# A fourth weight block per quarter of the first stage, and half of the gate sums during the output projection

## What was changed

Each quarter of the first stage takes a fourth block, that of the second query group. PSUM has no banks free to accumulate it over the quarters (banks 6 and 7 alternate with the sums), so the partial product of each of the first three quarters is copied to SBUF by ScalarE, and VectorE adds them; the last quarter's is added from PSUM. In a quarter, the four sums are now spread between the blocks. Gate groups 24 to 31 are loaded into the space of the hidden state (`hThi`, `hTlo`) once the query blocks have been done, and multiplied between blocks 30 and 34. The orders on ScalarE, VectorE and the transfer queues follow.

```diff
             def load_first_w(g):
-                load_w(g // 4, g % 4, block_src(w_qkv, g // 3, (NB, NB + 1, 0)[g % 3]), first=g < 4)
+                load_w(g // 4, g % 4, block_src(w_qkv, g // 4, (NB, 0, NB + 1, 1)[g % 4]), first=g < 4)
...
-                load_first_w(3 * c + 2)
+                load_first_w(4 * c + 2)
                 load_g(c + 1, 2)
-                load_mods(8 * c + 12, 2)
+                load_first_w(4 * c + 3)
                 load_g(c + 1, 3)
-                load_mods(8 * c + 14, 2)
-                load_first_w(3 * c + 3)
-                load_first_w(3 * c + 4)
+                load_mods(8 * c + 12, 4)
+                load_first_w(4 * c + 4)
+                load_first_w(4 * c + 5)
...
# ScalarE
+            def q1_part(c, b):
+                if b == 0:
+                    act.wait_ge(q1_pe, c + 1)
+                else:
+                    act.wait_ge(pe_done, 4 * c + 4)
+                A((q1a, q1b, q1c)[c][:, b], ps[:, 6 + c % 2], ACT.Copy).then_inc(q1_evac, 1)
...
             sums_out(0)
+            hi(0, 0)
             for c in range(4):
                 act.wait_ge(hf_done, c + 1)
                 A(hThi[:, 4 * c:4 * c + 4], nT[:, 4 * c:4 * c + 4], ACT.Copy).then_inc(hhi_done, 1)
-                for g in range(3 * c, 3 * c + 3):
-                    hi(g // 4, g % 4)
-                if c < 3:
-                    sums_out(c + 1)
+                hi(c, 1)
...
+                if c < 3:
+                    hi(c, 2)
+                    hi(c, 3)
+                    q1_part(c, 0)
+                    sums_out(c + 1)
+                    hi(c + 1, 0)
+                    q1_part(c, 1)
...
# VectorE
             for c in range(4):
                 modulate(c)
+                lo(c, 0, (0,))
                 h_lo(c)
-                lo_of(3 * c)
+                lo(c, 0, (1,))
...
# GpSimd's transfers
             def load_gate(p):
+                if p >= 24:
+                    if p < 28:
+                        pool.wait_ge(pe_done, p)
+                    else:
+                        pool.wait_ge(g_step, p - 3)
+                    pool.dma_start(glate[p % 4], mod_h[p // GP, p % GP]).then_inc(late_loaded[p % 4], 16)
+                    return
...
# TensorE, first stage
             for c in range(4):
                 pe.wait_ge(h_ready, c + 1)
-                for e in range(3):
-                    g = 3 * c + e
-                    if e < 2 or c == 3:
-                        project(g // 4, c, hThi, hTlo, 2 * e, half_done, slot=g % 4)
-                        if c < 3:
-                            sums(c + 1, (2 * e, 2 * e + 1))
-                    else:
-                        project(g // 4, c, hThi, hTlo, 2 * e, half_done, slot=g % 4, halves=(0,))
-                        columns(c + 1)
-                        project(g // 4, c, hThi, hTlo, 2 * e, half_done, slot=g % 4, halves=(1,))
+                project(c, c, hThi, hTlo, 0, half_done, slot=0)
+                if c < 3:
+                    sums(c + 1, (0,))
+                project(c, c, hThi, hTlo, 2, half_done, slot=1)
+                if c < 3:
+                    sums(c + 1, (1,))
+                    project(c, c, hThi, hTlo, 4, half_done, slot=2, halves=(0,))
+                    sums(c + 1, (2,))
+                    last_q(c, 0)
+                    sums(c + 1, (3,))
+                    project(c, c, hThi, hTlo, 4, half_done, slot=2, halves=(1,))
+                    columns(c + 1)
+                    last_q(c, 1)
...
# TensorE, output projection
             o_block(30)
+            gate_sums(24)
+            gate_sums(25)
             o_block(31)
+            gate_sums(26)
+            gate_sums(27)
...
             o_block(32)
+            columns(6, 4)
+            gate_sums(28)
+            gate_sums(29)
             o_block(33)
+            gate_sums(30)
+            gate_sums(31)
+            o_block(34)
+            columns(7, 5)
+            o_block(35)
             spread(diag1, 0, 4, 0)
-            o_block(34)
+            o_block(36, (0,))
+            o_block(37, (0,))
             pe.wait_ge(half_evac, 14)
             spread(diag1, 1, 6, 0)
```

More of the change, by code:

```diff
@@ L80, in build @@
         cb = sb("cb", [P, D])
-        hThi = sb("hThi", [P, KT, T], F32R)
-        hTlo = sb("hTlo", [P, KT, T], F32R)
+        glate = []
+        hT_parts = []
+        for name in ("hThi", "hTlo"):
+            hbase = (nc.sbuf_base + 31) // 32 * 32
+            hT_parts.append(sb(name, [P, KT, T], F32R))
+            glate += [nc.alloc_sbuf_tensor_at(f"{name}_g{e}", [P, GP * N], F32, offset=hbase + e * GP * N * 4)[:, :]
+                      for e in range(2)]
+        hThi, hTlo = hT_parts
         ident = sb("ident", [P, P])
@@ L124, in build @@
         qs = at("qs", 32, [P, HB, N])
+        qs0 = at("qs0", 70, [P, HB, N])
+        q1a, q1b, q1c = (at(f"q1{e}", kb, [P, HB, N]) for e, kb in (("a", 74), ("b", 32), ("c", 36)))
         qr = at("qr", 36, [P, HB, N])
@@ L165, in build @@
         gate_loaded = [sem(f"gate_loaded{s}") for s in range(2)]
+        late_loaded = [sem(f"late_loaded{s}") for s in range(4)]
         acc_step = sem("acc_step")
@@ L305, in _ @@
[L305 to L308, removed]
+                load_mods(8 * c + 12, 4)
+                load_first_w(4 * c + 4)
+                load_first_w(4 * c + 5)
+            load_first_w(14)
+            load_first_w(15)
+            load_mods(32, 2)
             load_block(16)
-            load_mods(38, 1)
+            load_mods(34, 1)
             load_block(17)
-            load_mods(39, 1)
+            load_mods(35, 2)
@@ L328, in _ @@
+            load_mods(40, 2)
+            load_block(23)
+            load_mods(42, 2)
+            load_block(24)
+            load_mods(44, 2)
+            load_block(25)
+            load_mods(46, 1)
+            load_block(26)
+            load_mods(47, 3)
+            load_block(27)
+            load_mods(50, 1)
+            load_block(28)
+            load_mods(51, 4)
+            load_block(29)
             load_mods(55, 2)
-            load_block(26)
+            load_block(30)
             load_mods(57, 2)
-            load_block(27)
@@ L332, in _ @@
[L332 to L338, removed]
             load_block(31)
-            load_mods(68, 1)
+            load_mods(59, 3)
             load_block(32)
-            load_mods(69, 2)
+            load_mods(62, 2)
             load_block(33)
+            load_mods(64, 3)
+            load_block(34)
+            load_mods(67, 4)
+            load_block(35)
@@ L356, in _ @@
             load_block(38)
+            load_mods(77, 2)
+            load_block(39)
             load_mods(79, 1)
-            for g in range(39, 48):
+            for g in range(40, 48):
                 load_block(g)
@@ L544, in evac_q @@
                 if b == 0:
-                    act.wait_ge(rope_c, i + 2)
-                half_ready(half_done, i + 4, 3 + i, b)
+                    act.wait_ge(rope_c, i + 1)
+                half_ready(half_done, i + 2, 2 + i, b)
                 A(qs[:, b], ps[:, b], ACT.Copy).then_inc(half_evac, 1)
[L549 to L561, removed]
-                else:
[L563 to L575, removed]
+            kqv_out(0, 0)
@@ new lines, in _ @@
+            kqv_out(0, 1)
+            hi_of(14)
+            kqv_out(1, 0)
+            kqv_out(1, 1)
+            hi_of(15)
+            kqv_out(2, 0)
+            kT_out()
+            kqv_out(2, 1)
+            act.wait_ge(half_evac, 6)
+            act.dma_start(vS[0:CHUNK], vr[CHUNK:P, 0]).then_inc(v_shift, 16)
+            act.dma_start(vS[CHUNK:P], vr[0:CHUNK, 1]).then_inc(v_shift, 16)
+            hi_of(16)
+            qT_out(0)
+            hi_of(17)
+            probs(0, 0)
+            probs(0, 1)
@@ new lines, in _ @@
+            hi_of(18)
+            normalise(0, 0)
+            normalise(0, 1)
+            hi_of(19)
+            pT_out(0)
+            qT_out(1)
+            oT_out(0)
+            evac_q(2, 0)
+            hi_of(20)
+            probs(1, 0)
+            evac_q(2, 1)
+            hi_of(21)
+            sums_out(4)
+            probs(1, 1)
+            hi_of(22)
+            normalise(1, 0)
+            normalise(1, 1)
+            hi_of(23)
+            pT_out(1)
+            qT_out(2)
+            oT_out(1)
@@ L577, in copy_y @@
+            hi_of(24)
+            probs(2, 0)
+            evac_q(3, 0)
+            sums_out(5)
+            probs(2, 1)
+            evac_q(3, 1)
+            hi_of(25)
+            normalise(2, 0)
+            normalise(2, 1)
+            hi_of(26)
             def copy_y(w, bank):
@@ L621, in _ @@
             hi_of(33)
-            copy_y(0, 6)
+            sums_out(6)
+            copy_y(0, 0)
             square_y(0)
             hi_of(34)
-            copy_y(1, 0)
-            grow_evac(0, 4, 0)
+            copy_y(1, 6)
             hi_of(35)
+            sums_out(7)
+            square_y(1)
+            act.wait_ge(g_step, 32)
```

(281 more changed lines are left out.)

123 lines of the change are left out of this document (34 added, 89 removed).

## The program it belongs to

```python
mod = silu(c) @ mod_w + mod_b                       # 2048 -> 6 * 2048
sh_m, sc_m, gt_m, sh_f, sc_f, gt_f = split(mod, 6)
h = rms_norm(x, g0) * (1 + sc_m) + sh_m
qkv = h @ w_qkv                                     # 2048 -> 2048 q, 512 k, 512 v
y = softmax_with_sinks(band(rope(q), rope(k))) @ v  # 32 query heads, 8 kv heads, chunks of 64
x = x + gt_m * rms_norm(y @ w_o, g1)
h = rms_norm(x, g2) * (1 + sc_f) + sh_f
gate, up = split(h @ w_in, 2)                       # 2048 -> 2 * 5632
x = x + gt_f * rms_norm((silu(gate) * up) @ w_out, g3)
```

## Baseline

| what | value |
|---|---|
| median of 3 runs | 1109.51 us (1107.82 to 1110.27) |
| profiled execution, own time | 1111.31 us |
| its span in the profile | 1109.5 us |
| TensorE matmuls busy | 1058.5 us, 95% |
| VectorE busy | 686.7 us, 62% |
| ScalarE busy | 484.6 us, 44% |
| bytes moved | 288.23 MB, mean 260 GB/s |
| wait of the projection matmuls for the low parts (`lo`), whole span | 20.2 us |

### Profiler output for the unedited kernel

One profiled execution on the slowest core, in us unless ns is written; L12 is line 12 of the kernel. 1 busy time (PEld: TensorE's weight loads), 2 busy tenths in 40 slices (PEclk: granted clock), 3 DMA queues, 4 the chain that ended last, 5 costly groups with the idle time before them and its releaser, 6 DMA issues.

```text
span 1109.5 us, 13579 instructions
## 1 busy us (share of the span) xinstructions
PE 1058.5 (95%) x4968; PEld 841.4 (76%) x4968; DVE 686.7 (62%) x874; ACT 484.6 (44%) x616; POOL 25.1 (2%) x35
## 2 busy tenths in 40 slices
PE   5788899999999999999999999999999999999996
PEld 2556575667788887888888888888888888888885
DVE  3677677868779787667676644444444544445556
ACT  4322246558756634434343343343433444444443
POOL 0000000000010000000000000000000000000001
PEclk9899899999999999999999999999999999999999
DMA  9999999987786596678777655555554555555542
GB/s 363 414 416 418 416 340 367 385 361 283 267 337 259 172 350 248 256 275 319 267 284 277 252 189 189 189 189 189 189 190 155 187 195 190 195 199 196 197 152 76
DMA packets 50599, 288.23 MB, mean 260 GB/s; under 512 B 6401, under 2 KB 6401, under 8 KB 23937
## 3 DMA queue, kind: packets, MB, share of 16 engines
q1 hardware_dynamic: 47090, 268.47, 64.8%
q0 software_dynamic: 2304, 16.78, 3.7%
q10 hardware_dynamic: 1168, 2.49, 0.7%
HBM read 285.36 MB, written 2.10 MB: 259 GB/s over the span
## 4 chain that ended last, share of the span: by engine, by line
PE 86%; DMA 6%; DVE 4%; ACT 2%; issue 1%; SPq 0%; POOL 0%; DVEq 0%; ACTq 0%; POOLq 0%
PE ps L1372 26%; PE ps L1374 26%; PE ps L1373 26%; DMA mraw<-in_mod_w 3%; DMA graw<-in_mod_h 3%; PE ps L1396 3%; DVE wlo L787 1%; PE ps L1430 1%; ACT whi L417 1%; DVE mraw L798 1%; PE ps L1406 1%; PE ps L1530 1%; PE ps L1512 1%; PE ps L1629 1%; DVE nT L838 1%
## 5 line engine op out<-in xcount | busy, mean ns | idle before, releaser
L787 DVE TENSOR_TENSOR wlo<-raw,whi 128x1024 fp32r<-128x1024 f32 x336 | 396.4, 1221 | 303.8 <-ACT whi L417 303.7
L1372 PE MATMUL ps<-whi,hThi 128*128 128x512 f32 x1232 | 488.9, 397 | 20.2 <-DVE wlo L787 20.2
L417 ACT ACTIVATE whi<-raw 128x2048 fp32r<-128x2048 f32 x168 | 321.4, 1915 | 397.4 <-PE ps L1374 381.6
L1373 PE MATMUL ps<-wlo,hThi 128*128 128x512 f32 x1232 | 483.6, 393 | 0.0
L1374 PE MATMUL ps<-whi,hTlo 128*128 128x512 f32 x1232 | 483.3, 392 | 0.0
L1372 PEld LDWEIGHTS ps<-whi,hThi 128*128 128x128 f32 x1232 | 233.4, 189 | 86.5 <-issue 39.0
L1374 PEld LDWEIGHTS ps<-whi,hTlo 128*128 128x128 f32 x1232 | 233.4, 189 | 49.1
L1373 PEld LDWEIGHTS ps<-wlo,hThi 128*128 128x128 f32 x1232 | 233.7, 190 | 47.2
L798 DVE CUSTOM_DVE_ANT_0 mraw<-mraw,cb,mbias 128x1024 f32<-128x1024 f32 x64 | 81.1, 1279 | 36.0 <-DMA mraw<-in_mod_w 35.7
L798 DVE CUSTOM_DVE_ANT_0 mraw<-mraw,cb,modT 128x1024 f32<-128x1024 f32 x64 | 81.5, 1282 | 20.5 <-DMA mraw<-in_mod_w 20.2
L1372 PE MATMUL ps<-whi,oThi 128*128 128x512 f32 x112 | 45.1, 403 | 0.0
(11 more groups left out here) (168 smaller groups left out, 525.8 us busy)
## 6 DMA issues: line engine op xcount, KB each, us to landing
raw<-in_w_in SPq DMA_DIRECT2D x88, 1024.0 KB, 4.8
mraw<-in_mod_w SPq DMA_DIRECT2D x128, 512.0 KB, 7.0
raw<-in_w_out SPq DMA_DIRECT2D x44, 1024.0 KB, 4.8
raw<-in_w_qkv SPq DMA_DIRECT2D x24, 1024.0 KB, 11.4
graw<-in_mod_h SPq DMA_DIRECT2D x16, 1024.0 KB, 15.2
graw<-in_mod_h POOLq DMA_DIRECT2D x16, 1024.0 KB, 9.0
raw<-in_w_o SPq DMA_DIRECT2D x16, 1024.0 KB, 5.6
x<-in_x ACTq DMA_DIRECT2D x2, 1024.0 KB, 8.4
```

Source lines behind the costliest of these rows:

```text
L417: A(split_of(q, s)[0], raw[:, s], ACT.Copy).then_inc(hi_done, 1)
L787: V.tensor_tensor(low[:, k], raw[:, s, k], high[:, k].bitcast(F32), ALU.subtract).then_inc(done, 1)
L1372: mm(dst, hi, high[:, n], start=start, stop=False)
L1373: mm(dst, hi, low[:, n], start=False, stop=False)
```

## Forecast, written ahead of the run

TensorE sets the end but waits for transfers in the first stage; 1109.5 - 26 - 1.9 + 14 + 1 = 1096.6, stated as 1096 us, 8 times in 10 between 1087 and 1105.

## On the chip

About level: a run takes 0.39% less time than it did.

The kernel after takes 1105.53 us, median of 12 runs (1103.51 to 1108.69), the kernel before 1110.11 us in 12 runs beside them: a ratio of 0.9961, 95% interval 0.9944 to 0.9978. That is faster by 4.6 us, half a microsecond above the forecast range and a third of the gain forecast. The span of the profiled execution went from 1109.5 to 1103.8 us, by 5.7 us.

The account below looks back on a forecast made before the run.

Parts of the forecast that it names:

- its last cost term: Whole kernel: spare VectorE additions and the later gate columns may cost 1 us.
- the cost of the pauses between the quarters: First stage: TensorE waits three times for evacuation, rounding and low part, about 3 us each plus clock loss, 14 us in all.
- to the output projection: Eight megabytes of gate weights move to the output projection; by its count the gate waits, 5.4 us, go.
- the strongest way to a slower kernel: After the output projection: late gate groups and modulation weights delay VectorE, TensorE stands some 15 us, 1115 us; chance of slower 0.08.
- The idle time and the gate waits that were to be freed (26 us): First stage and query blocks: 14.05 us idleness, 6.7 us lower clock and 5.4 us gate waits would be freed.
- The first quarter's start: First stage: starts about 1.9 us sooner, as ScalarE's 1.81 us split no longer stands between hidden state and matmuls.
- arrive early: First stage: with four blocks per twelve megabytes instead of three per eleven, transfers arrive early in every quarter after the first.
- The slow clock that was reckoned in: Between first-stage quarters: the clock lost after each of three pauses costs some 1.7 us more each.

## Review

### Why the direction was right and the time too low

The forecast was 1096 us, in a range of 1087 to 1105 us; the kernel takes 1105.53 us. The direction was right. The step that failed is its last cost term, that VectorE's additions and the later gate columns "may cost 1 us": the later gate columns cost 12.0 us. Another term, the cost of the pauses between the quarters, was some 5 us too high, and that hid a part of the miss.

**The main cause.** During the output projection TensorE has to spread the attention gate, a column vector, into rows. It comes to that spread 17.0 us sooner than before, in terms of equal work, and then stands still for 9.8 us and restarts at half clock. The stretch from that spread to the norm takes 36.1 us where the work in it takes 24.1. The gate's column vector is made on VectorE behind two modulation pieces, whose weights land at 321.9 us, 5.2 us after VectorE was ready for them, behind 2 MB of residual on a transfer queue that is full. Before the change the vector was made well ahead of these pieces, and they stood ahead of the residual; the change turned both orders round. With the vector made ahead of the pieces and the residual loaded behind them, all other things as they are, the stretch took 24.7 us and the kernel 1096.20 us (0.9901 of before, interval 0.9867 to 0.9935, against 0.9961, 0.9944 to 0.9978). Either move alone gave a part: 1100.18 us with only the vector moved, 1099.54 us with only the residual moved.

**What the forecast did not price.** It moved eight megabytes "to the output projection" as if the transfers had room there, with no row for that stretch. From 240 to 318 us the kernel before has a DMA share of 0.74 at 274 GB/s. The change adds the 8 MB of gate weights, and it also postpones modulation pieces: in the program's order 44 of them instead of 53 stand ahead of the first output block, so nine more, 4.5 MB, come later. The share became 1.01 at 400 GB/s, some 9.8 MB more in the same 78 us. With only the 8 MB left out, the spread waited 0.7 us. The forecast did name this course as the strongest way to a slower kernel, with 15 us of standstill; it took it for unlikely, and it came to 12 us.

**The idle time and the gate waits that were to be freed (26 us).** The clock (0.92 to 1.00 from 48 to 132 us) and the 5.4 us of waits for gate groups came back as reckoned. The idle time of that stretch fell from 14.05 to 8.11 us only, since pauses between quarters were nothing new. TensorE's waits from 48 to 140 us, two lines before the change and one after it:

```profile
PE ps L1372 <- DVE wlo L787: 11.7, 3, 5.4
PE ps L1406 <- DMA graw<-in_mod_h: 2.4, 1, 2.4
PE ps L1433 <- DVE hTlo L880: 8.7, 3, 2.9
```

Only 2.4 us of the idle time ended directly with a transfer. The other 11.7 us were three pauses at the start of a quarter, for the low part of its first block, and three of 2.9 us for the low part of the hidden state took their place. The forecast counted the old ones as freed in full and the new ones as added; the difference is what was won. The first quarter's start came as forecast: from the last matmul group before it to its first product 5.25 us pass instead of 7.13, 1.9 us less.

That the transfers would "arrive early" in every quarter after the first is only half the truth: TensorE did not wait for them in a quarter, but they still ran at a share of 1.02 at 416 GB/s all through that stretch, so no slack shows there. The Trainium skill, page "DMA: Bandwidth & Descriptors", section "Where 436 GB/s comes from", has transfers from HBM bound by about 358 GB/s for a core, half of what the two cores of a stack share, and gives 435 GB/s as the ceiling of the ports. The 416 GB/s measured here, with one core at work, lie above the first and under the second; the measurement decides, and the room in a stretch is to be reckoned by it.

**The new wait between quarters (14 us).** The mechanism was right, the size too high: with the evacuation of the last partial product ahead of the rounding of the next quarter TensorE stands 2.89 us, three times, 8.7 us. The slow clock that was reckoned in after each did not come in this profile, which reads 1.00; where it came in another execution of the same first stage, a quarter took 1.6 us longer. So the first stage and the gates together gave 17.0 us up to the spread, where the forecast's terms to that point come to 26 + 1.9 - 14 = 13.9; how the rest of the difference divides is open.

**Which part does what.** With the fourth block alone and all sixteen gate groups between the query blocks, the kernel took 1109.62 us, a ratio of 1.0004: the first stage's lead went into 7.2 us of waits for gate groups ahead of the spread and 4.6 us of loss behind it, where the two pieces landed 5.0 us late behind the residual and held back a low part. So the late groups are what lets the lead through. Their transfers delay the two pieces together with the residual ahead of these: with the late groups not loaded VectorE did not wait for the two pieces at all, and with the residual loaded behind them it waited 0.2 us.

### What to carry to other kernels

When work is moved from a stretch that waits for transfers to one that does not, add the moved and the postponed bytes to the second stretch and compare them with the rate at which the first one ran: here 0.74 became 1.01. In the full queue here the order counted, so small results with a long chain behind them (here a vector of 16 columns that GpSimd, TensorE and ScalarE wait for) go ahead of anything that waits for a transfer, and data that is needed late (here the 2 MB residual) goes behind. And a gain in one stage is to be followed, by equal work, to the end: 17 us of lead became 5 within 36 us.

### What had not been expected of the hardware

The same 2.89 us wait between quarters lowered TensorE's clock in some executions and not in others. Two stretches that come right after the first such wait and around the second, in the kernel after:

```profile
72.00:84.00 12.00, 12.00 (x61) 8.31 (x59) 9.51 (x13) 2.09 (x2) 0.00 (x0) 1.00 1.01 418
96.00:108.00 12.00, 9.11 (x45) 6.61 (x44) 10.28 (x16) 4.58 (x4) 0.00 (x0) 1.00 1.02 416
```

and in the kernel with the gate's vector made ahead of the two pieces and the residual loaded behind them, whose first stage is the same and has the same waits:

```profile
72.00:84.00 12.00, 12.00 (x50) 8.77 (x50) 9.55 (x13) 1.92 (x1) 0.00 (x0) 0.86 1.02 420
96.00:108.00 12.00, 9.11 (x38) 7.24 (x38) 8.61 (x15) 5.25 (x4) 0.00 (x0) 0.86 1.02 414
```

From the start of the second quarter to that of the third it takes 30.8 us at a clock of 1.00 (70.97 to 101.75) and 32.4 us with the part at the lower level (71.01 to 103.41). Two of the six profiles with this first stage have it, this one and the one without the late gate groups, and both reach the spread of the gate later than the kernel after (322.30 and 320.70 us against 317.99). It may account for some of the spread of the times, from 1103.51 to 1108.69 us, but that is not shown.

GpSimd and VectorE held each other up where they overlapped: GpSimd's `diag`, which feeds the spread, took 2.80 us beside the low parts and 1.89 us where VectorE stood idle (with the vector made ahead of the pieces), and the pair of low parts beside it 4.05 us instead of 2.36. The Trainium skill, page "GPSIMD Engine Reference", section "1. Specifications", says that GpSimd shares its SBUF interfaces with VectorE and contends with instructions of two SBUF inputs; the low part is one of these, and the trace agrees.
